# Start offsets of the stationary operands of TensorE's split multiplies: all 256 bytes past a 512-byte multiple, against four different offsets

### Which function is being tuned?

```python
for layer in range(2):                      # first block
    h = rms_norm(x, norm1_g)
    proj = h @ w_in                         # 1024 x 3600
    ...                                     # mLSTM heads and dilated attention on proj
    x = x + concat(y_m, y_a) @ w_out        # 1024 x 1024
    u = relu(rms_norm(x, norm2_g) @ w_up)   # 1024 x 4096
    x = x + (u * u) @ w_down                # 4096 x 1024
x = rms_norm(x, final_g)
for layer in range(2):                      # second block
    h = hybrid_mixer(x, ...)                # w_in 1024 x 2576, gating, linear attention, w_out
    x = layer_norm(ALPHA * x + h)
    if layer == 0:
        f = (silu(x @ w_gate) * (x @ w_up)) @ w_down          # hidden width 2816
    else:
        f = 0
        for e in range(8):                                    # two experts per token
            f += gates[:, e] * ((silu(x @ g[e]) * (x @ u[e])) @ d[e])   # hidden width 3584
    x = layer_norm(ALPHA * x + f)
```

### What does the change do?

The pad ahead of x_hi goes from 64 elements past a line of 128 elements to 16, the pad ahead of h_hi from 64 to 48, and the experts' xe_hi begins 8 elements past a line instead of 64; he_hi begins 2080 instead of 2048 elements behind xe_hi. In bytes past a multiple of 512 the stationary operands begin at 64 (x), 192 (h), 32 (xe) and 160 (he), where all began at 256. The low parts stay whole multiples of 512 bytes behind the high ones. The buffers laid out behind each pad move with it; the weight slots stay on multiples of 512 bytes. No instruction, no wait and no order changes.

```diff
 LINE = 128
-APART = 64
@@
         x_t_at = top[0]
-        pad(APART)
+        pad(16)
         x_hi = take("x_hi", [P, KT, S], F32R)
         x_lo = take("x_lo", [P, KT, S], F32R)
@@
-        pad(APART)
+        pad(48)
         shared = top[0]
         h_hi = take("h_hi", [P, 32, S], F32R)
         h_lo = take("h_lo", [P, 32, S], F32R)
@@
         o += 8
-        o += -(o - APART) % LINE
+        o += -(o - 8) % LINE
         xe_hi, xe_lo = (at(f"xe_{n}", o + 1024 * i, [P, KT // 4, 4 * P], F32R) for i, n in enumerate(("hi", "lo")))
-        he_hi, he_lo = (at(f"he_{n}", o + 2048 + FFE * i, [P, FFE // NW, 4 * P], F32R) for i, n in enumerate(("hi", "lo")))
-        o += 2048 + 2 * FFE
+        he_hi, he_lo = (at(f"he_{n}", o + 2080 + FFE * i, [P, FFE // NW, 4 * P], F32R) for i, n in enumerate(("hi", "lo")))
+        o += 2080 + 2 * FFE
```

### Where does the old version spend its time?

The page is one execution under the profiler, slowest core; times in us unless marked ns, Lnnn a source line. Parts: engine busy times, 40 slices in busy tenths (PEclk is TensorE's granted clock), DMA queues, the critical chain, the costliest instruction groups (busy, mean ns, idle before and its releaser), DMA issues.

```text
span 2275.8 us, 27474 instructions
## 1 busy us (share of the span) xinstructions
PE 2135.4 (94%) x9880; PEld 1751.7 (77%) x9880; DVE 1621.4 (71%) x1546; ACT 1205.4 (53%) x1010; POOL 75.1 (3%) x78
## 2 busy tenths in 40 slices
PE   6989998998999897999887999999999999999996
PEld 5777887767788685888676887878787887888785
DVE  4776553686565466455475888889788888988887
ACT  4434543443444252444342767767676767767674
POOL 0300000030100100000100000000000000000000
PEclk9999999989999898999997999999999999999998
DMA  5413455330545443555334989989897989899894
GB/s 208 147 38 120 179 185 186 121 120 19 192 184 185 148 162 116 187 190 187 135 111 148 353 325 372 368 325 369 324 370 313 379 304 392 325 369 369 326 370 170
DMA packets 74641, 534.28 MB, mean 235 GB/s; under 512 B 8496, under 2 KB 8656, under 8 KB 10304
## 3 DMA queue, kind: packets, MB, share of 16 engines
q1 hardware_dynamic: 72288, 525.43, 61.1%
q0 software_dynamic: 2272, 7.76, 1.0%
HBM read 532.11 MB, written 1.05 MB: 234 GB/s over the span
## 4 chain that ended last, share of the span: by engine, by line
PE 84%; DVE 10%; issue 3%; ACT 2%; DMA 1%; DVEq 0%; SPq 0%; ACTq 0%
PE bank L2013 13%; PE bank L2015 13%; PE bank L2014 13%; PE bank L1630 11%; PE bank L1632 11%; PE bank L1631 11%; DVE w_lo L885 2%; PE bank L1649 2%; PE bank L1671 2%; PE bank L2046 1%; ACT w_hi L608 1%; PE bank L1658 1%; DVE conv L1305 1%; PE bank L1949 1%; PE bank L1861 1%
## 5 line engine op out<-in xcount | busy, mean ns | idle before, releaser
L885 DVE TENSOR_TENSOR w_lo<-raw,w_hi 128x2048 fp32r<-128x2048 f32 x499 | 1125.1, 2296 | 249.2 <-ACT w_hi L608 238.9
L608 ACT ACTIVATE w_hi<-raw 128x2048 fp32r<-128x2048 f32 x499 | 924.7, 1909 | 108.6 <-PE bank L1632 99.5
L1630 PE MATMUL bank<-w_hi,x_hi 128*128 128x512 f32 x944 | 382.5, 405 | 39.0 <-DVE x_lo L923 29.2
L1632 PE MATMUL bank<-w_lo,x_hi 128*128 128x512 f32 x944 | 374.7, 397 | 0.0
L1631 PE MATMUL bank<-w_hi,x_lo 128*128 128x512 f32 x944 | 374.4, 397 | 0.0
L2013 PE MATMUL bank<-w_hi,xe_hi 128*128 128x512 f32 x896 | 353.6, 395 | 0.5 <-DVE w_lo L885 0.5
L2015 PE MATMUL bank<-w_lo,xe_hi 128*128 128x512 f32 x896 | 349.5, 390 | 0.0
L2014 PE MATMUL bank<-w_hi,xe_lo 128*128 128x512 f32 x896 | 348.8, 389 | 0.0
L1630 PEld LDWEIGHTS bank<-w_hi,x_hi 128*128 128x128 f32 x944 | 182.2, 193 | 81.1 <-issue 35.1
L1632 PEld LDWEIGHTS bank<-w_lo,x_hi 128*128 128x128 f32 x944 | 181.3, 192 | 39.5
L1631 PEld LDWEIGHTS bank<-w_hi,x_lo 128*128 128x128 f32 x944 | 182.4, 193 | 35.8
(11 more groups left out here) (301 smaller groups left out, 1849.3 us busy)
## 6 DMA issues: line engine op xcount, KB each, us to landing
raw<-in_weights SPq DMA_DIRECT2D x499, 1024.0 KB, 4.8
const<-in_const POOLq DMA_DIRECT2D x1, 1028.0 KB, 10.1
x<-in_x SPq DMA_DIRECT2D x1, 1024.0 KB, 5.2
gb<-in_ln_mix_g POOLq DMA_DIRECT2D x2, 512.0 KB, 4.0
gb<-in_ln_mix_b POOLq DMA_DIRECT2D x2, 512.0 KB, 5.0
gb<-in_ln_ffn_g POOLq DMA_DIRECT2D x2, 512.0 KB, 4.0
gb<-in_ln_ffn_b POOLq DMA_DIRECT2D x2, 512.0 KB, 5.2
out_x<-x SPq DMA_DIRECT2D x1, 1024.0 KB, 3.9
```

Source lines behind the costliest of these rows:

```text
L608: act.activation(w_hi[splits.slot(body, k)][:, :], raw[slot][:, :], ACT.Copy).then_inc(*me.up(s.hi_made))
L885: dve.tensor_tensor(w_lo[slot][:, :], raw[slot][:, :], w_hi[high][:, :].bitcast(F32), ALU.subtract)\
L1630: pe.matmul(out, hi[:, kt, rows], w_hi[high][:, cols], start=kt == 0, stop=False)
L1632: mm = pe.matmul(out, hi[:, kt, rows], w_lo[low][:, cols], start=False, stop=kt == kts - 1)
```

### How fast was the old version?

| | |
|---|---|
| time, median of 2 runs | 2281.52 us (2279.31 to 2283.74) |
| the profiled execution's own time | 2277.8 us |
| its span in the trace | 2275.8 us |
| PE busy | 2135.4 us (94%), 9880 multiplies |
| PEld busy (weight loads, overlap PE) | 1751.7 us (77%) |
| DVE busy | 1621.4 us (71%) |
| ACT busy | 1205.4 us (53%) |
| granted TensorE clock, mean | 0.969 of 2.4 GHz |
| chain that ended last | PE 84%, DVE 10%, issue 3%, ACT 2%, DMA 1% |

### What did the forecast say?

The prediction took TensorE, busy for 94% of the span, to bound the kernel. It took 2 us off for a possible smaller step and added nothing for a clash: 2281.5 - 2 = 2279.5 us, between 2248 and 2306 us.

### Did it help?

The kernel now needs 1.4% more time.

The changed kernel takes 2313.33 us (2313.16 to 2313.50) against 2281.52 us: the ratio is 1.0145, with a 95% interval of 1.0127 to 1.0164. It is slower by 31.8 us; against 19 later executions of the kernel before, with a median of 2279.51 us, by 33.8 us. The spans of the two profiled executions are 2311.1 and 2275.8 us.

The account below looks back on a forecast made before the run.

Parts of the forecast that it names:

- TensorE's step is what counts: Whole kernel: TensorE is busy for 94% of the span, so only the step between its multiplies counts.
- at most 2.9 ns of the step depend on addresses: Split multiplies: at most about 2.9 ns each might go, 7896 x 2.9 ns = 23 us; held less likely than not.
- 10.4 ns of the 13.3 ns that aren't streaming: Gate products exceed streaming by 10.4 ns, so most of the split multiplies' 13.3 ns looked like a fixed stationary-operand changing cost.
- A single even step: Multiplies in steady work: one even step shows no sign of stalls, so nothing is added for a clash.
- its witness for a fixed cost: Gate products with 16 stationary columns: even steps of 117.1 ns for 256 columns, 10.4 ns above 106.7, whatever the offset.
- The rival named: All 7896 split multiplies: new offsets make loads and slabs clash, 8 ns each, 63 us, 2345 us; over 2% slower: 0.10.
- Its price for one family: Experts' input alone at a bad offset: 2688 multiplies by the same 8 ns step growth, 22 us.
- Over 2% slower: Whole kernel: the outcome of a time more than 2% above 2281.5 us, given a chance of 0.10.

### Why the prediction of no change was wrong

**The main cause.** The change moved the stationary operands of 7896 split multiplies (x and h, and the experts' xe and he) from a start that agrees with that of the weight slots modulo 256 bytes to starts 64, 192, 32 and 160 bytes from it, and from then on TensorE took 5.7 to 5.9 ns more for each multiply of x, xe and he (227.4 to 233.3 ns from start to start) and 2.1 ns more for h. TensorE bounds the kernel, so that is the time: counts times differences are 42.2 us, the spans differ by 35.3 and the medians by 31.8 us (2281.52 to 2313.33). The distance between the two operands sets the step, and not the start of either: when the weight slots themselves were moved by 64 bytes and x and xe put 256 bytes beyond them, at 320 bytes, these stepped by 227.4 and 227.2 ns, though x at 64 bytes, the same start modulo 256, had stepped by 233.3 against slots at 0; and h and he, which began at 256 bytes as in the kernel before, stepped by 228.9 and 229.0 ns. That kernel took 1.0008 times that of before.

**That TensorE's step is what counts: right.** In the experts' stage PE was busy for 99.82 of 100 us, and from its first multiply on that stage grew by 23.0 us, where 2688 x 5.8 + 1344 x 5.7 ns = 23.3 us. Ahead of the experts less arrived: 12.3 us up to their first multiply, where counts times differences are 18.9 us. There the full-clock steps from one split multiply to the next add up to 16.2 us more (828.6 to 844.8 us), and all the rest, steps at half clock, small multiplies and waits, took 3.9 us less. Two parts of that are seen. TensorE's waits for low parts of the weights fell from 4.2 to 2.6 us. And the granted clock was 0.50 for 119.5 us of this stage, where it had been so for 126.3 us. With all operands on multiples of 512 bytes it was so for 129.7 us, and the stage was 2.8 us longer than before at unchanged steps. How much of the 3.9 us the clock is was not isolated.

**That at most 2.9 ns of the step depend on addresses: wrong, and this is the step that failed.** The prediction took 10.4 ns of the 13.3 ns that aren't streaming as fixed, and so bounded what the new starts could win; for what they could lose it added nothing to its sum. That term was 5.3 ns a multiply on the mean. A single even step was its reason for seeing no stalls. It shows that nothing varies there; it doesn't show that nothing can be lost elsewhere. The unevenness came with the new starts: nearly all steps of x were 226 or 227 ns before, and 230 to 236 after. The products that were its witness for a fixed cost, of 16 stationary columns for the gates, couldn't bear it. Their two operands lie behind the same pad and keep their distance in every kernel, so their step of 117.1 ns before and 117.3 after says nothing of a change of distance. Nor is their cost fixed: with x_hi at 192 bytes and gw_hi at 64 they stepped by 113.9 ns, so that 3.2 of the 10.4 ns went. Which address does it stays open, as their distance was the same there. For the split multiplies none of the eight distances measured has a mean below 226.8 ns, so nothing was won, as the prediction had held for likely; whether the 13.3 ns are fixed isn't shown.

**The rival named: right in kind.** The prediction named as the strongest way to a slower kernel that 256 bytes is the offset at which loads and slabs keep clear of each other, and priced the clash at the new ones with 8 ns on all multiplies, 63 us. Measured were 5.3 ns on the mean (42.2 us / 7896). Its price for one family, 22 us for the experts' input, came to 2688 x 5.8 ns = 15.6 us. Over 2% slower was given one chance in ten. No row of the kernel before held a second offset for the same kind of multiply, which was a reason to leave the range open upwards, not to close it at 2306 us. Of its picture the distance held; that it must be 256 bytes out of 512 did not, as a distance of 0 gave the same steps and 1.0003 times the time.

**What it isn't.** Neither VectorE, ScalarE, GpSimd nor DMA takes part: 131 steps of x that overlap none of them have a mean of 233.5 ns, and 1221 that overlap engines and DMA have 233.3. The Trainium skill, page "SBUF — State Buffer" (its opening line), says that engine ports and DMA ports can't contend with each other; by that rule transfers couldn't be the cause, and the trace agrees. Nor is it the product: with the offsets exchanged between owners x stepped by 229.2 ns at 192 bytes and h by 233.3 at 64.

**Two reads that aren't independent.** With no other engine and no DMA at work, the step of x is 227.5 ns at a distance of 256 bytes and 233.5 ns at 64. The Trainium skill, page "TensorE: Matmul & The Clock Gate", section "Step-by-step: what each phase is for", says that TensorE has two independent read ports, one for the streaming operand and one for the load, and that the load takes nothing from the running multiply's reading. The measurement decides: by their distance the two do cost each other time. That the load and the slab meet in SBUF is the reading that fits all runs; what they share wasn't tried, nor why 192 bytes cost a third of what most others do. A period of 256 bytes rests on one pair, 0 and 256 bytes, which step alike.

### What carries over to other kernels?

In a stream of 512-column float32r multiplies, each with a new stationary operand, let the stationary operand and the moving one begin at the same address modulo 256 bytes: here any of six other distances cost 5.2 to 7.5 ns of 227, a seventh (192) 2 ns. In these kernels a block of 128 stationary columns is 512 bytes long and a slab 2048, so the starts of the buffers alone decide. With such blocks it is enough to align all large buffers to 256 bytes; the pad of 256 bytes against the slots brought nothing over 0 (ratio 1.0003, interval 0.9994 to 1.0013). When a profile shows one even step everywhere, what isn't streaming in it bounds what can be won there, and says nothing of what moving the addresses can lose.

### What did the runs show of the hardware?

The clash isn't seen at half the clock. Window row and timeline of PE in the changed kernel, x at 64 bytes, where the granted clock is 0.50 (1.2 GHz); the starts are 5 steps apart.

```profile
39.30:42.30 3.00, 3.00 (x8) 2.32 (x8) 3.00 (x2) 0.81 (x1) 0.00 (x0) 0.50 0.26 109
```

```profile
39.42 0.63 PE L1631 MATMUL bank<-w_lo,x_hi 128*128 128x512 f32 x1
...
41.56 0.63 PE L1630 MATMUL bank<-w_hi,x_lo 128*128 128x512 f32 x1
```

The mean of all steps between split multiplies that lie wholly in such stretches is 426.6 ns in the changed kernel (67 steps), 426.6 before (58 steps) and 426.7 with x at 128 bytes (65 steps), next to 512 / 1.2 = 426.7 ns. So both the 13.3 ns beyond streaming and the clash appear at 2.4 GHz alone. The Trainium skill, page "TensorE: Matmul & The Clock Gate", section "Wait — 56ns, not 53.3ns?", gives exactly N / 1.2 GHz from start to start at the low clock, and the trace agrees; at the high clock it gives N / 2.4 GHz + 2.5 ns, 215.7 ns for 512 columns, and here, with a load for each multiply, the smallest mean is 226.8 ns.

Also not expected: the step has two low places over the distance, 227 ns at 0 and 229 ns at 192 bytes, and not a worst place at the far side. Distances finer than 32 bytes weren't tried. And the step of the products with 16 stationary columns moved with the addresses too, from 117.1 to 113.9 ns, at an unchanged distance between its operands; with x_hi at 128 bytes it was 113.3, 117.2, 114.4 and 113.3 ns in the four such products of the kernel, so something beside the distance has a part in it.
